# Sums of squares and four modulation columns on TensorE at a kernel's head, and other places for the modulation columns of the first FFN

## What was changed

At the head the first weight unit is loaded ahead of x, and its split comes before the squares. TensorE sums each square tile over the partitions itself, eight groups of four matmuls with one moving column, and VectorE no longer adds squares. Columns 3, 7, 11 and 15 of the first sixteen are made on TensorE (eight matmuls each, from a tile laid out for it) between the first units' parts; the others stay on VectorE. The sixteen tiles have seven places instead of five. In the first FFN's first third, 25 columns instead of 20 go to the up pairs, from pair 0 instead of pair 3, and 15 instead of 20 to the down units; their tiles have up to five places in the pairs instead of three.

```diff
+FIRST_PLACE = (0, 1, 2, 5, 3, 4, 0, 6, 1, 2, 4, 5, 0, 1, 2, 6)
+FIRST_PLACES = 7
+FIRST_ON_PE = (3, 7, 11, 15)
...
-MOD_PLACES = [[(0, 0, n) for n in (3, 3, 3, 3, 4, 4, 4, 4, 5, 5, 5, 5, 6, 6, 6, 6, 7, 7, 7, 7)]
-              + [(0, 1, d) for d in (0, 0, 0, 1, 1, 1, 2, 2, 2, 3, 3, 3, 4, 4, 5, 5, 6, 6, 7, 7)]
+FIRST_EARLY, FIRST_PAIRS = 6, 25
+MOD_PLACES = [[(0, 0, n) for n in (0, 0, 0, 1, 2, 2, 3, 3, 3, 3, 4, 4, 4, 4, 5, 5, 5, 5, 6, 6, 6, 6, 7, 7, 7)]
+              + [(0, 1, d) for d in (0, 0, 1, 1, 2, 2, 2, 3, 3, 3, 4, 4, 5, 6, 7)]
...
+        front_slot = late_slot + [piece(4 * D, D), piece(5 * D, D)]
+        def front_place(t):
+            m = t - MOD_FIRST
+            if m < FIRST_EARLY:
+                return (4, 5, 2)[m % 3]
+            if m < FIRST_PAIRS:
+                return (4, 5, 2, 0, 1)[(m - FIRST_EARLY) % 5]
+            return (0, 1, 2, 3)[(m - FIRST_PAIRS) % 4]
...
+            load(0)
             for k in range(KT):
                 sp.dma_start(xT[:, k, :], xt[k, :, :]).then_inc(x_in[k], 16)
-            first_mod(0)
-            first_mod(1)
-            load(0)
             load(1)
-            first_mod(2)
-            first_mod(3)
+            for t in range(4):
+                first_mod(t)
             load(2)
             load(3)
...
+            def fetch_front(t):
+                pool.wait_ge(mod_done, front_free(t))
+                if t == MOD_FIRST + FIRST_EARLY + 3:
+                    pool.wait_ge(t_split, 3)
+                if t == MOD_FIRST + FIRST_PAIRS + 3:
+                    pool.wait_ge(t_split, 4)
+                pool.dma_start(tile_slot(t), mod_t[t, :, :]).then_inc(ring_in[(t - MOD_FIRST) % MOD_SEMS], 16)
...
-                if k >= 3:
-                    act.wait_ge(first_added, k - 2)
-                act.activation(ssum[:, :] if k == 0 else sq[:, k % 2, :], xT[:, k, :], ACT.Square).then_inc(sq_ready, 1)
+                if k >= 2:
+                    act.wait_ge(first_added, k - 1)
+                act.activation(sq[:, k % 2, :], xT[:, k, :], ACT.Square).then_inc(sq_ready, 1)
...
+            act.activation(cond_col[:, :], cond_col[:, :], ACT.Silu).then_inc(cond_turned, 1)
+            hi(0)
             for k in range(KT):
                 first_square(k)
-            hi(0)
...
+                    if t in FIRST_ON_PE:
+                        n = FIRST_ON_PE.index(t)
+                        dve.wait_ge(column_summed, n + 1)
+                        dve.tensor_tensor(modc[:, col:col + 1], bank[OB][:, KT + n:KT + n + 1], cols[:, col:col + 1], ALU.add)\
+                            .then_inc(mod_done, 1)
+                        return
...
-                if st in NORM:
-                    lo(LAST_UNIT[st] - 1)
+                lo(LAST_UNIT[st] - 1 if st in NORM else 1)
                 split_roots(j, NB)
...
-                    lo(0)
-                    lo(1)
+                    dve.wait_ge(cond_spread, 1)
+                    mod_column(0)
+                    mod_column(1)
                     dve.wait_ge(rb_ready, st + 1)
...
-            for k in range(1, KT):
-                dve.wait_ge(sq_ready, k + 1)
-                if k >= 2:
-                    dve.wait_ge(first_added, k - 1)
-                dve.tensor_tensor(ssum[:, :], ssum[:, :], sq[:, k % 2, :], ALU.add).then_inc(first_added, 1)
-            dve.wait_ge(cond_spread, 1)
-            mod_column(0)
-            mod_column(1)
+            lo(0)
             spread_rstd(0)
...
-                pe.wait_ge(first_added, KT - 1)
-                for b in range(NB):
-                    ins = pe.matmul(bank[OB][:, b:b + 1], ssum[:, b * P:(b + 1) * P], ones[:, 0:1], start=(b == 0),
-                                    stop=True, skip_group_check=True)
-                ins.then_inc(stat_done, 1)
+                for k in range(KT):
+                    pe.wait_ge(sq_ready, k + 1)
+                    for b in range(NB):
+                        ins = pe.matmul(bank[OB][:, b:b + 1], sq[:, k % 2, b * P:(b + 1) * P], ones[:, 0:1],
+                                        start=(k == b == 0), stop=(k == KT - 1), skip_group_check=True)
+                    ins.then_inc(first_added if k < KT - 1 else stat_done, 1)
                 pe.wait_ge(root_ready, 1)
                 spread(bank[RB], 0, 0).then_inc(rb_ready, 1)
+                pe.wait_ge(cond_turned, 1)
+
+            def first_column(n):
+                t = FIRST_ON_PE[n]
+                tile = tile_slot(t).rearrange("p (k n) -> p k n", k=KT)
+                pe.wait_ge(first_in[FIRST_PLACE[t]], 16 * FIRST_PLACE[:t + 1].count(FIRST_PLACE[t]))
+                for k in range(KT):
+                    ins = pe.matmul(bank[OB][:, KT + n:KT + n + 1], tile[:, k, :], cond_col[:, k:k + 1], start=False,
+                                    stop=(k == KT - 1), skip_group_check=True)
+                ins.then_inc(column_summed, 1)
...
+                first_column(0)
                 for k in range(KT):
                     last = part(0, k)
                     if k:
                         part(2, k - 1)
+                    if k % 2 == 1 and k < KT - 1:
+                        first_column((k + 1) // 2)
```

More of the change, by code:

```diff
@@ L35 @@
 MOD_FIRST = 2 * KT
-MOD_SLOTS = 5
+FIRST_PLACE = (0, 1, 2, 5, 3, 4, 0, 6, 1, 2, 4, 5, 0, 1, 2, 6)
+FIRST_PLACES = 7
+FIRST_ON_PE = (3, 7, 11, 15)
 MOD_RING = 4
+MOD_SEMS = 5
 NCOL = 2 * MOD_COLS + 2 * KT + 5
@@ L175, in build @@
         cond = sb("cond", [P, D])
+        cond_col = sb("cond_col", [P, KT])
         act_tmp = sb("act_tmp", [P, 2, SEQ])
@@ L218, in piece @@
             return arena[:, at:at + n]
-        mod_slot = [piece(D * n, D) for n in (4, 5)] + [mod_tile[:, :]] + [tile.rearrange("p a n -> p (a n)") for tile in (act_tmp, sq)]
+        first_slot = [piece(D * 4, D), piece(D * 5, D), mod_tile[:, :], piece(D * 2, D), piece(D * 3, D)] + [tile.rearrange("p a n -> p (a n)") for tile in (act_tmp, sq)]
         ring_slot = [mod_tile[:, :]] + [piece(n * D, D) for n in (2, 3, 4)]
@@ L225, in late_first, with front_free @@
         def late_first(t):
-            return FFN_TILES[2] if t >= FFN_TILES[2] else FFN_TILES[1] + KT if t >= FFN_TILES[1] else MOD_FIRST
-        def late_three(t):
-            return 6 if t >= FFN_TILES[1] else 18
+            return FFN_TILES[2] if t >= FFN_TILES[2] else FFN_TILES[1] + KT
         def late_place(t):
-            m, n = t - late_first(t), late_three(t)
-            return m % 3 if m < n else (m - n) % 4
+            m = t - late_first(t)
+            return m % 3 if m < 6 else (m - 6) % 4
+        front_slot = late_slot + [piece(4 * D, D), piece(5 * D, D)]
[6 more added lines that the diff above has]
+            return (0, 1, 2, 3)[(m - FIRST_PAIRS) % 4]
+        def front_free(t):
+            return max([u + 1 for u in range(MOD_FIRST, t) if front_place(u) == front_place(t)], default=MOD_FIRST)
         def tile_slot(t):
             if t < MOD_FIRST:
-                return mod_slot[t % MOD_SLOTS]
+                return first_slot[FIRST_PLACE[t]]
             if FFN_TILES[1] <= t < FFN_TILES[1] + KT:
                 return ring_slot[t % MOD_RING]
-            return late_slot[late_place(t)]
+            return late_slot[late_place(t)] if t >= FFN_TILES[1] else front_slot[front_place(t)]
         gains = cols[:, GAIN_AT:GAIN_AT + 2 * KT]
@@ L366, in build @@
             sem("silu_ready"), sem("cond_spread"), sem("cond_kept"), sem("first_added"))
-        first_in = [sem(f"first_in{s}") for s in range(MOD_SLOTS)]
-        ring_in = [sem(f"ring_in{s}") for s in range(MOD_RING)]
+        first_in = [sem(f"first_in{s}") for s in range(FIRST_PLACES)]
+        cond_turned, column_summed = sem("cond_turned"), sem("column_summed")
+        turn_in = sem("turn_in")
+        ring_in = [sem(f"ring_in{s}") for s in range(MOD_SEMS)]
         mod_done, h_full = sem("mod_done"), sem("h_full")
@@ L441, in first_mod @@
             def first_mod(t):
[L442 to L446, removed]
+                held = [u + 1 for u in range(t) if FIRST_PLACE[u] == FIRST_PLACE[t]]
+                if held:
+                    sp.wait_ge(mod_done, held[-1])
+                elif t == FIRST_ON_PE[1]:
+                    sp.wait_ge(stat_done, 1)
+                sp.dma_start(tile_slot(t), mod_t[first_tile(t), :, :]).then_inc(first_in[FIRST_PLACE[t]], 16)
             def load_ahead(a):
                 sp.dma_start(ahead(a), w_units[AHEAD_UNITS[a], :, :]).then_inc(ahead_in[a % 2], 16)
+            load(0)
             for k in range(KT):
                 sp.dma_start(xT[:, k, :], xt[k, :, :]).then_inc(x_in[k], 16)
-            first_mod(0)
-            first_mod(1)
-            load(0)
             load(1)
-            first_mod(2)
-            first_mod(3)
+            for t in range(4):
+                first_mod(t)
             load(2)
@@ L508, in _ @@
                                pattern=[[-1, P]], channel_multiplier=1).then_inc(const_ready, 1)
+            def fetch_front(t):
```

(26 more changed lines are left out.)

## The computation

```python
cond = jax.nn.silu(c)
for i in range(DEPTH):
    mod = cond @ mod_w[i] + mod_b[i]              # 9 * 1024 values of a layer
    sh1, sc1, g1, sh2, sc2, g2, sh3, sc3, g3 = jnp.split(mod, 9, axis=-1)
    h = modulate(rms_norm(x), sh1, sc1)           # rms_norm(x) * (1 + sc1) + sh1
    x = x + 0.5 * g1[:, None, :] * swiglu(h, ffn1_w_gu[i], ffn1_w_down[i])
    h = modulate(rms_norm(x), sh2, sc2)
    ...                                           # mixer
    x = x + g2[:, None, :] * y
    h = modulate(rms_norm(x), sh3, sc3)
    x = x + 0.5 * g3[:, None, :] * swiglu(h, ffn2_w_gu[i], ffn2_w_down[i])
    x = rms_norm(x, post_gain[i])
```

## Where the time went without the edit

| | |
|---|---|
| median of 3 runs | 1941.39 us (1941.29 to 1942.87) |
| the profiled execution's own time | 1945.74 us, span 1943.9 us |
| TensorE matmul busy | 1905.0 us (98%) |
| VectorE busy | 1508.9 us (78%) |
| ScalarE, GpSimd busy | 967.1 us, 211.8 us |
| TensorE's longest waits from 100 to 200 us | 5.7 us for ScalarE (`sq`, L702), 1.9 us for VectorE (`xT`, L1408), 0.9 us for VectorE (`hid_lo`, L1476) |
| VectorE busy, 130 to 180 us | 19.18 of 20 us from 140 to 160, 19.90 of 20 from 160 to 180 |
| TensorE's granted clock | 0.63 from 174 to 178 us, 0.51 from 178 to 182, 1.00 after |
| DMA share | 0.92 from 0 to 20 us, 1.00 from 20 to 32, 0.99 from 32 to 40, 0.33 from 40 to 60 |

### One profiled run, no edit

One profiled execution on the slowest core, in us unless ns is written; L12 is line 12 of the kernel. 1 busy time (PEld: TensorE's weight loads), 2 busy tenths in 40 slices (PEclk: granted clock), 3 DMA queues, 4 the chain that ended last, 5 costly groups with the idle time before them and its releaser, 6 DMA issues.

```text
span 1943.9 us, 29256 instructions
## 1 busy us (share of the span) xinstructions
PE 1905.0 (98%) x11364; PEld 1691.3 (87%) x11364; DVE 1508.9 (78%) x2264; ACT 967.1 (50%) x1556; POOL 211.8 (11%) x245
## 2 busy tenths in 40 slices
PE   7998999999999999999999999999999999999998
PEld 5887989878888889999888998978888889899897
DVE  7779889689869799897888988876555478578485
ACT  5323635554645426446543553655564556346264
POOL 3121000016630120000011000001111000000000
PEclk9999999999999999999999999999999999999999
DMA  8686353323143684533367544323223232423232
GB/s 304 217 286 240 102 187 111 112 81 100 33 132 104 209 280 136 191 132 98 98 194 240 173 138 141 105 95 115 87 78 107 60 98 76 131 83 122 78 100 75
DMA packets 76411, 264.84 MB, mean 136 GB/s; under 512 B 8897, under 2 KB 11073, under 8 KB 76274
## 3 DMA queue, kind: packets, MB, share of 16 engines
q1 hardware_dynamic: 55296, 190.34, 30.2%
q0 software_dynamic: 20256, 72.02, 11.0%
q10 hardware_dynamic: 722, 0.61, 0.1%
HBM read 260.66 MB, written 2.13 MB: 135 GB/s over the span
## 4 chain that ended last, share of the span: by engine, by line
PE 83%; DVE 10%; DMA 3%; issue 2%; POOL 1%; ACT 1%; SPq 0%; DVEq 0%; ACTq 0%; POOLq 0%
PE bank L1840 15%; PE bank L1845 15%; PE bank L1841 15%; PE bank L1920 11%; PE bank L1921 11%; PE bank L1922 11%; DMA arena<-in_mod_t_dram 2%; DVE arena L1193 2%; DVE wlo L1103 1%; DVE arena L1657 1%; DVE top L1656 1%; PE bank L2326 1%; PE bank L2343 1%; PE bank L2258 1%; PE bank L2102 1%
## 5 line engine op out<-in xcount | busy, mean ns | idle before, releaser
L1845 PE MATMUL bank<-hid_lo,whi 128*128 128x512 f32 (+1 forms) x856 | 328.1, 383 | 0.9 <-DVE hid_lo L1476 0.9
L1840 PE MATMUL bank<-hid_hi,whi 128*128 128x512 f32 (+1 forms) x856 | 328.8, 384 | 0.0
L1841 PE MATMUL bank<-hid_hi,wlo 128*128 128x512 f32 (+1 forms) x856 | 328.1, 383 | 0.0
L1840 PE MATMUL bank<-h_hi,whi 128*128 128x512 f32 x784 | 313.4, 400 | 5.2 <-ACT h_hi L757 2.8
L1841 PE MATMUL bank<-h_hi,wlo 128*128 128x512 f32 x784 | 307.1, 392 | 0.0
L1920 PE MATMUL bank<-h_hi,whi 128*128 128x256 f32 x1024 | 291.3, 284 | 8.0 <-ACT sq L702 6.1
L642 ACT ACTIVATE whi<-wraw 128x1024 fp32r<-128x1024 f32 x210 | 219.4, 1053 | 150.5 <-PE bank L1845 130.1
L1921 PE MATMUL bank<-h_hi,wlo 128*128 128x256 f32 x1024 | 290.6, 284 | 0.0
L1922 PE MATMUL bank<-h_lo,whi 128*128 128x256 f32 x1024 | 290.5, 284 | 0.0
L1103 DVE TENSOR_TENSOR wlo<-wraw,whi 128x1024 fp32r<-128x1024 f32 x196 | 238.1, 1223 | 58.3 <-ACT whi L642 57.9
L1845 PE MATMUL bank<-h_lo,whi 128*128 128x512 f32 x784 | 278.8, 392 | 2.2 <-POOL h_lo L539 2.1
(11 more groups left out here) (292 smaller groups left out, 3350.0 us busy)
## 6 DMA issues: line engine op xcount, KB each, us to landing
wraw<-in_w_units_dram SPq DMA_DIRECT2D x306, 512.0 KB, 3.8
arena<-in_mod_t_dram POOLq DMA_DIRECT2D x95, 512.0 KB, 5.3
mod_tile<-in_mod_t_dram POOLq DMA_DIRECT2D x33, 512.0 KB, 5.4
wraw<-in_w_units_dram SPq DMA_DIRECT2D x32, 384.0 KB, 3.2
arena<-in_w_units_dram SPq DMA_DIRECT2D x10, 512.0 KB, 4.3
arena<-in_mod_t_dram SPq DMA_DIRECT2D x7, 512.0 KB, 5.8
xT<-in_xt_dram SPq DMA_DIRECT2D x8, 256.0 KB, 4.3
sq<-k_roots POOLq DMA_DIRECT2D x8, 256.0 KB, 3.6
```

Source lines behind the costliest of these rows:

```text
L1840: pe.matmul(dst, whi[:, w, k, :], hi_, start=first, stop=False)
L1841: pe.matmul(dst, wlo[:, w, k, :], hi_, start=False, stop=False)
L1845: return pe.matmul(dst, whi[:, s % RING, k, :], lo_, start=False, stop=last)
```

## A guess before measuring

The prediction took TensorE's queue to set the end in this stretch. It summed 1941.4 + 8 (loss at the head) - 9.7 (gain in the first FFN) to about 1940 us, within 1932 to 1948.

## Timing with the edit

The edit hardly moved the run time (+0.31%).

The changed kernel takes 1948.71 us (median of 8 runs, 1947.48 to 1949.88) beside 1942.60 us of the kernel before on the same chip (8 runs, 1941.29 to 1944.02). The ratio is 1.0031 with a 95% interval of 1.0022 to 1.0040, so it is slower by about 6 us.

The account below looks back on a forecast made before the run.

Parts of the forecast that it names:

- two-part account: Whole kernel: the head loses about 8 us on TensorE, the first FFN's first down projection gains 9.7 us.
- The pace of the sums: Head: TensorE's passes take 0.116 us each after the first group; sum at 16 to 17 us, 3.5 us later.
- the strongest way to a slower time: Head: one-column passes leave TensorE at the slow pace throughout; sum near 22 us, time 1946 us.
- The clock's return: Head: an earlier full clock on TensorE may return 1 us.
- The columns: Head, after the second h_lo at 26.72 us: three columns lengthen TensorE's work by 5.5 us, the first falls into a wait.
- The head in all: Head: later sum and three columns, less an earlier full clock, lose about 8 us.
- without a gap to 48.5 us: Head of the kernel before: TensorE ran without a gap from 26.72 to 48.5 us, so added work lengthens it.
- The places in the first FFN: First down projection: five columns fewer end the 5.75 and 1.9 us waits and about 2 us of half clock; 9.7 us gained.

## Looking back

### Why the prediction was wrong

The forecast was 1940 us, no change, within 1932 to 1948; measured were 1948.7 us beside 1942.6, slower by 0.31%. The two-part account was right in its parts: a loss at the head, a gain in the first FFN. The head's loss was mis-sized: put at 8 us, it was 20 us at the head's end and 15 us in the time.

**The cause.** Giving TensorE the sum of the squares and four columns of modulation at the head costs 13 to 14 us: with both back on VectorE and the rest of the change kept, the kernel took 1934.7 us instead of 1948.7 (13.0 us less when each is taken against the kernel before on its own chip). The sum alone put back gave 7.2 us, the columns alone 9.6 us; the two overlap. The kernel before with nothing changed but the places of the 48 columns gains 8.7 us (1933.7 us beside 1942.35). Between that and the changed kernel lie 15 us; the 1 to 2 us of them that the two jobs leave, beside the early first weight unit and the order of the sixteen tiles, are not clear of the noise. A loss of 15 us and a gain of 8.7 are the 6 us measured.

**The pace of the sums: wrong, and the largest part of the error at the head.** TensorE now sums the squares in eight groups of eight passes, a pass being a weight load with one moving column behind it. I priced them at 0.116 us a pass, the pace of such passes later in the kernel, after one slow group, and put the sum at 16 to 17 us. The 64 passes took 13.81 us, 0.216 us each, and the sum came at 22.2 us, 9.4 us later than in the kernel before instead of 3.5. I had named this as the strongest way to a slower time, with 1946 us; it should have been the base case, since the eight passes of the kernel before at this very place took 1.87 us, at the slow pace, and no row showed such passes at a higher pace before the dense matmuls had begun.

**The clock's return: wrong in sign.** I gave 1 us back for an earlier full clock. In the kernel before, TensorE's matmuls of 512 columns take 0.63 us until about 31.6 us and 0.39 us after; in the changed kernel until about 49.5 us. Their starts lie 0.43 us apart before that moment and 0.23 us after. These are the two levels, 1.2 and 2.4 GHz: in the trace of the kernel with the places alone the granted clock is 0.50 from 27.7 to 31.0 us, and there too the same matmuls last 0.63 us and start 0.43 us apart. For the first part of the head the views print 1.00 in every trace; the traces hold no clock entry for that time, and in the kernel before and the changed one the first entry is the rise itself, at 31.7 and 49.7 us. A run with 22 more matmuls of 512 columns around the sums kept TensorE busy from 2.6 to 29.8 us, all of it at the slow level. The Trainium skill, page "TensorE: Matmul & The Clock Gate", section "What's actually happening", says that "the default state is throttled, and activity releases the throttle". The slow level at the start agrees; but 13.8 us in which the profile shows TensorE busy with one-column passes didn't release it, and which activity would have is left open here.

**The columns: right in kind, too small because of the same slow pace.** I put three of the four on the path at 1.84 us each, 5.5 us, and expected the first to fall into a wait. It did; the other three took 3.41, 1.84 and 1.84 us, 7.1 us. They stand in TensorE's queue between the first units' matmuls, where it has no idle time to give. With the four columns on VectorE again the head ended at 60.2 us instead of 70.2, though VectorE then had four columns more: VectorE had the time, TensorE hadn't. In a run with x loaded ahead of the first weight unit again, the trace shows the full pace from 37 us on, and there all three took 1.84 us, as forecast. From the second tile's low part (h_lo) to the head's end TensorE took 33.2 us in the changed kernel and 27.6 us in that run, for the same work: the 5.6 us between them are the slow pace alone.

**The head in all.** Predicted 8 us; by the first matmul after the first four units (70.21 us beside 50.16), 20.05. The later sum and what follows it until the second tile's h_lo make 10.3 us (37.02 beside 26.72); the other 9.75 us lie behind that, where three columns take 7.1 us and more matmuls run at the slow pace. The forecast took TensorE to run without a gap to 48.5 us in the kernel before; by its rows it was 48.85, and nothing hangs on the difference.

**The places in the first FFN: right.** Five columns leave the first down projection, and I expected that to end the waits there. Predicted 9.7 us. The 5.75 us wait of TensorE for ScalarE's split of combined weights, the 1.9 us before it and the low clock after it are gone in the changed kernel and in the kernel with the places alone, which gained 8.7 us by its median. Traces of single executions show 12 us regained up to the sparse attention; the profiled execution of the kernel before was slower than its median, so the median is the better measure.

**A rival that didn't explain it.** The first weight unit ahead of x isn't what makes the sums late: with x first they began at 8.34 us instead of 8.36, since TensorE is busy with the spread of the conditioning vector until then. That run took 1947.1 us, 1.6 us less, with an interval that overlaps the changed kernel's.

### What to carry to other kernels

Price work that moves to TensorE at a kernel's head by the rows of that place, not by the same instruction later in the kernel: here a one-column pass cost 0.216 us at the head and 0.116 us later. A matmul with one moving column cost TensorE about its whole weight load here: the weight loads of the 64 passes fill 13.7 of their 13.8 us. So the 16 passes of one column of modulation took 1.84 to 3.5 us, against 1.27 us on VectorE, and only the one that fell into a wait of TensorE cost nothing in the traces (the first weight matmul starts at 29.99 us with it and at 30.09 us with the columns on VectorE). When a change has two parts that act in different places, measure them apart: here one gained 8.7 us and the other hid it by losing 15.

### What the runs showed of the hardware that was not expected

The profile's busy share doesn't tell TensorE's pace: a stretch of 27 us without a gap stayed at the slow level. The granted clock in the views doesn't tell it there either, since they print 1.00 for the time ahead of a trace's first clock entry, so two durations of the same instruction have to be compared.

As far as these traces show, the moment at which the pace rises isn't set by TensorE's own work alone. In the trace with x first it was about 37 us, in that of the changed kernel 49.5 us, though TensorE's instructions had started within 0.02 us of each other in the two until 37 us. The head ended at 64.6 us in the one and at 70.2 us in the other. A rise need not last, either: with the four columns back on VectorE the granted clock went from 1.00 to 0.50 between 38.3 and 41.6 us, after TensorE had waited 2.3 us for an h_lo, and then stayed at 1.00 to the end of the head.

GpSimd's small power operation (128 x 4) took 1.03 us in the kernel before and in the kernel with the places alone. It took 1.93 us in the changed kernel and in the five runs derived from it, where VectorE's split of a weight unit runs beside it:

```profile
22.29 1.22 DVE L1132 TENSOR_TENSOR wlo<-wraw,whi 128x1024 fp32r<-128x1024 f32 x1
...
22.46 1.93 POOL L549 TENSOR_TENSOR rstd<-var,minus_half 128x4 f32<-128x4 f32 x1 [20.40 <-DVE var L1251]
```

The Trainium skill, page "SBUF — State Buffer", section "SBUF: two separate sides", says that VectorE and GpSimd share a pair of ports as an exclusive lock, taken also by a VectorE operation with two SBUF inputs against a GpSimd operation that reads SBUF. The extra 0.9 us agree with it: the split has two such inputs and ended at 23.5 us, and the power operation ended 0.9 us after that. No run changed the split's place and nothing else, so the lock as the cause is not shown.
